# Hybrid decoder layer: five more load slots, four buffers of squares, and an earlier place for the last softmax chain

### Which function is being tuned?

```python
def reference(x, p, norm_g, w_in, ...):
    h = rms_norm(x, norm_g[l])                                # x: (1, 512, 2048)
    proj = jnp.einsum('bsd,de->bse', h, w_in[l])
    q, k, v, g_attn, xr, g_lru, m_attn, m_lru = jnp.split(proj, split_points, axis=-1)
    q, k = rms_norm(q, ...), rms_norm(k, ...)                 # 8 heads of 128
    ya = moba_attention(q, k, v) * jax.nn.silu(g_attn)        # 2 blocks of 256: plain causal attention
    xr = causal_depthwise_conv(xr, conv_w[l], conv_b[l])
    yb = rg_lru(xr, ...) * jax.nn.silu(g_lru)
    ua = ya @ w_up_attn[l]
    ub = yb @ w_up_lru[l]
    merged = jax.nn.sigmoid(m_attn) * ua + jax.nn.sigmoid(m_lru) * ub
    x = x + merged @ w_out[l]
    pg = jax.nn.sigmoid(rms_norm(x, ple_norm_g[l]) @ w_ple_gate[l] + b_ple_gate[l])
    return x + (p[l] @ w_ple[l]) * pg
```

### What does the change do?

Two places of the ring of three serve the x rows, so that the third place's memory (`third`, 2 slots) takes loads from the end of its last unit on. The memory of the keys (`keys`, 2 slots) takes loads after the last scores and until the group `ua` begins, and half of the token buffer `tok` (1 slot) after the turn of `gl`; `ya` is written to `sig` instead. The load of x1 and of the gate biases, which lie where the keys were, waits until the slots there have been used. The squares of x get four buffers, two of them in the memory of `scratch`. The last k_take steps and the last softmax chain (scores, k_root, exp) get a slack of -9 us. The softplus constants are computed later, among the other steps, and the columns of constants are loaded by SyncE ahead of the first slab. Two more slabs of groups stand in the stretch of the softmax (`FILL_SLABS`), and some assumed durations change. The diff without its unchanged lines:

```diff
@@ -66,10 +66,10 @@
-FILL_SLABS = 18
+FILL_SLABS = 20
-PE_LATE = {"gates": 1.5, "scores": 1.5, "probs_turn": 1.5, "q_turn": 1.5, "gl_turn": 1.5}
+PE_LATE = {"rstd": 1.5, "gates": 1.5, "scores": 1.5, "probs_turn": 1.5, "q_turn": 1.5, "gl_turn": 1.5}
@@ -115,9 +115,14 @@
+UNIT_SLABS = PAIR * len(UNITS)
+RING = [i % SPLITS for i in range(UNIT_SLABS)] + [(UNIT_SLABS + i) % 2 for i in range(XT_SLABS)]
+RING_AFTER = [max((j for j in range(i) if RING[j] == RING[i]), default=None) for i in range(len(RING))]
+THIRD_FREE = max(i for i in range(UNIT_SLABS) if RING[i] == 2)
-         ("rows", 2), ("probs", 4), ("ring", 6), ("px", 2), ("qg", 1)]
-RETIRED = {"merged": ("ua", 0), "x1g": ("out", 0)}
+         ("rows", 2), ("probs", 4), ("third", 2), ("keys", 2), ("tok", 1),
+         ("ring", 4), ("px", 2), ("qg", 1)]
+RETIRED = {"merged": ("ua", 0), "keys": ("ua", 0), "x1g": ("out", 0), "tok": ("out", 1)}
@@ -141,14 +146,17 @@
-            step("act", "x_sq", i, 1.07, [("act", "x_hi", i)] + ([("dve", "x_add", i - 2), ("pool", "x_add", i - 2)] if i >= 2
-                                                             else []), 9.0)
-            step("dve", "x_add", i, 1.25 if i else 0.45, [("act", "x_sq", i)] + ([("dve", "x_add", i - 1)] if i else []), 6.0)
-            step("pool", "x_add", i, 1.55 if i else 0.65, [("act", "x_sq", i)] + ([("pool", "x_add", i - 1)] if i else []))
+            step("act", "x_sq", i, 1.07, [("act", "x_hi", i)] + ([("dve", "x_add", i - 4), ("pool", "x_add", i - 4)] if i >= 4
+                                                             else []), 5.0)
+            step("dve", "x_add", i, 0.72 if i else 0.45, [("act", "x_sq", i)] + ([("dve", "x_add", i - 1)] if i else []), 6.0)
+            step("pool", "x_add", i, 1.9 if i else 0.65, [("act", "x_sq", i)] + ([("pool", "x_add", i - 1)] if i else []))
-        step("pool", "softplus", 0, 7.0, [("pool", "x_add", XT_SLABS - 1)], 5.0)
+        step("act", "lam", 0, 0.3, [("act", "x_hi", 0)], 8.0)
+        step("pool", "lam", 0, 0.4, [("act", "lam", 0)])
+        step("dve", "lam", 0, 0.4, [("pool", "lam", 0)], 8.0)
+        step("pool", "softplus", 0, 9.0, [("pool", "x_add", XT_SLABS - 1), ("dve", "lam", 0)], 5.0)
-            used = ("pe", "slab", splits[i - SPLITS]) if i >= SPLITS else None
+            used = ("pe", "slab", splits[RING_AFTER[i]]) if RING_AFTER[i] is not None else None
@@ -179,16 +187,16 @@
-            step("act", "k_take", n, 0.65, [("dve", "k_take", n), before], 1.0)
+            step("act", "k_take", n, 0.65, [("dve", "k_take", n), before], -9.0 if n >= len(K_ORDER) - 2 else 1.0)
-            step("act", "k_root", n, 2.0, [("pe", "scores", n), ("dve", "scores", n - 1) if n else None], 0.0 if last else 3.0)
+            step("act", "k_root", n, 2.0, [("pe", "scores", n), ("dve", "scores", n - 1) if n else None], -9.0 if last else 3.0)
-                 0.0 if last else 4.0)
-            step("act", "exp", n, 2.3, [("dve", "scores", n)], 0.0 if last else 3.0)
-            step("dve", "exp", n, 1.0, [("act", "exp", n)], 0.0 if last else 2.0)
+                 -9.0 if last else 4.0)
+            step("act", "exp", n, 2.3, [("dve", "scores", n)], -9.0 if last else 3.0)
+            step("dve", "exp", n, 1.0, [("act", "exp", n)], -9.0 if last else 2.0)
@@ -204,7 +212,8 @@
-                step("act", "take", g, 0.7 if name in ("ple", "q") else 1.5, [ends[g], ("dve", "root", 0)], 4.0)
+                step("act", "take", g, 0.7 if name in ("ple", "q") else 1.5, [ends[g], ("dve", "root", 0)],
+                     0.0 if name in ("ma", "ple") else 4.0)
@@ -288,6 +297,8 @@
+                 "third": ("pe", "slab", [s for s in self.plan if s[0] == "unit"][THIRD_FREE]),
+                 "keys": ("pe", "scores", QUAD - 1), "tok": ("pe", "gl_turn", 0),
@@ -454,8 +465,10 @@
-X1_AT = next(i for i, what in enumerate(STEPS.loads) if what[0] != "x" and
-             STEPS.start["dma", "load", what] > STEPS.end["pe", "probs_turn", QUAD - 1] + 8.0)
+X1_AT = next(i for i, what in enumerate(STEPS.loads) if what[0] != "x" and STEPS.start["dma", "load", what] >
+             max(STEPS.end["pe", "slab", STEPS.last_in["keys", h]] for h in range(2)) + 3.0)
+assert STEPS.start["dma", "load", STEPS.loads[X1_AT]] + 8.0 < STEPS.start["dve", "take", GROUP_OF["out", 0]]
...
@@ -527,7 +543,8 @@
-        x_sq = soft_stages
+        x_sq = [soft_stages[:, 0, :], soft_stages[:, 1, :]] + [
+            scratch[:, 2 * i:2 * i + 2, :].rearrange("p a n -> p (a n)") for i in range(2)]
@@ -545,6 +562,8 @@
+        with nc.sbuf_tensor("tok_stage", [P, SLAB], F32) as tok_stage:
+            pass
@@ -581,10 +600,10 @@
-            if area in ("merged", "x1g", "own", "qg", "heads"):
+            if area in ("merged", "x1g", "own", "qg", "heads", "tok"):
-                        "heads": heads_stage}[area][:, :]
-            return {"rows": row_stages, "stage": stage, "late": late_stages, "probs": probs_stages, "ring": ring_stages,
+                        "heads": heads_stage, "tok": tok_stage}[area][:, :]
+            return {"third": third_stages, "keys": key_stages, "rows": row_stages, "stage": stage, "late": late_stages, "probs": probs_stages, "ring": ring_stages,
@@ -661,6 +680,7 @@
+            sy.dma_start(cols[:, :], cols_in).then_inc(cols_loaded, 16)
@@ -668,6 +688,12 @@
+                    if area == "third":
+                        sy.wait_ge(slab_used, SPLIT_SLABS[THIRD_FREE] + 1)
+                    if area == "keys":
+                        sy.wait_ge(scored, QUAD)
+                    if area == "tok":
+                        sy.wait_ge(turned, max(TURN_NO["q_turn", 0], TURN_NO["gl_turn", 0]) + 1)
@@ -707,7 +733,8 @@
-                    sy.wait_ge(scored, QUAD)
+                    for h in range(2):
+                        wait_freed(sy, LOADS[LAST_LOAD["keys", h]][1])
@@ -745,11 +772,9 @@
-            pool.wait_ge(lam_exp, 1)
-            pool.tensor_scalar(den, z, 2.0, None, ALU.add).then_inc(lam_den, 1)
-                part = x_sq[:, i % 2, 0:SEQ]
+                part = x_sq[i % 4][:, 0:SEQ]
@@ -783,6 +808,9 @@
+                    if name == "lam":
+                        pool.wait_ge(lam_exp, 1)
+                        pool.tensor_scalar(den, z, 2.0, None, ALU.add).then_inc(lam_den, 1)
...
@@ -973,7 +1001,7 @@
-                        turn(name, n, tok[:, 0, :])
+                        turn(name, n, sig[:, :])
@@ -992,9 +1020,9 @@
-                if at >= SPLITS:
-                    sc.wait_ge(slab_used, SPLIT_SLABS[at - SPLITS] + 1)
-                sc.copy(w_hi[:, at % SPLITS, :], slot(LOAD_OF["w", w])).then_inc(w_hi_ready, 1)
+                if RING_AFTER[at] is not None:
+                    sc.wait_ge(slab_used, SPLIT_SLABS[RING_AFTER[at]] + 1)
+                sc.copy(w_hi[:, RING[at], :], slot(LOAD_OF["w", w])).then_inc(w_hi_ready, 1)
@@ -1015,17 +1043,14 @@
-                if i >= 2:
-                    sc.wait_ge(x_added, i - 1)
-                    sc.wait_ge(x_added_odd, i - 1)
-                sc.activation(x_sq[:, i % 2, :], slot(LOAD_OF["x", i]), ACT.Square).then_inc(x_squared, 1)
-            sc.dma_start(cols[:, :], cols_in).then_inc(cols_loaded, 16)
+                if i >= 4:
+                    sc.wait_ge(x_added, i - 3)
+                    sc.wait_ge(x_added_odd, i - 3)
+                sc.activation(x_sq[i % 4], slot(LOAD_OF["x", i]), ACT.Square).then_inc(x_squared, 1)
-            sc.wait_ge(mag_ready, 1)
-            sc.activation(softplus[:, 2, :], softplus[:, 1, :], ACT.Exp, scale=-1.0).then_inc(lam_exp, 1)
@@ -1033,6 +1058,9 @@
+                    if name == "lam":
+                        sc.wait_ge(mag_ready, 1)
+                        sc.activation(softplus[:, 2, :], softplus[:, 1, :], ACT.Exp, scale=-1.0).then_inc(lam_exp, 1)
...
@@ -1186,9 +1214,6 @@
-            dve.wait_ge(lam_den, 1)
-            dve.reciprocal(mag, den).then_inc(lam_inv, 1)
-            dve.tensor_tensor(qk_gain[:, :], cols[:, C_QG:C_QG + 1], cols[:, C_KG:C_KG + 1], ALU.mult).then_inc(gain_ready, 1)
@@ -1196,6 +1221,10 @@
+                    if name == "lam":
+                        dve.wait_ge(lam_den, 1)
+                        dve.reciprocal(mag, den).then_inc(lam_inv, 1)
+                        dve.tensor_tensor(qk_gain[:, :], cols[:, C_QG:C_QG + 1], cols[:, C_KG:C_KG + 1], ALU.mult).then_inc(gain_ready, 1)
@@ -1249,7 +1278,7 @@
-                        dve.tensor_tensor(tok[:, 0, :], v_acc[:, :], ga[:, :], ALU.mult).then_inc(ya_ready, 1)
+                        dve.tensor_tensor(sig[:, :], v_acc[:, :], ga[:, :], ALU.mult).then_inc(ya_ready, 1)
@@ -1278,8 +1307,7 @@
-                                wait_kept(dve, ("ya_turn", 0))
-                                wait_kept(dve, ("gl_turn", 0))
+                                wait_freed(dve, LOADS[LAST_LOAD["tok", 0]][1])
```

(9 more changed lines are left out.)

### What did one profiled run look like?

One profiled execution on the slowest core, in us unless ns is written; L12 is line 12 of the kernel. 1 busy time (PEld: TensorE's weight loads), 2 busy tenths in 40 slices (PEclk: granted clock), 3 DMA queues, 4 the chain that ended last, 5 costly groups with the idle time before them and its releaser, 6 DMA issues.

```text
span 497.5 us, 6698 instructions; the slowest of 8 cores (486.9 to 497.5 us)
## 1 busy us (share of the span) xinstructions
PE 468.7 (94%) x2233; PEld 273.4 (55%) x2233; DVE 187.2 (38%) x221; ACT 180.5 (36%) x228; POOL 53.6 (11%) x81
## 2 busy tenths in 40 slices
PE   5997999999899999999999999989999999999774
PEld 5675465665456555555655578625888863333110
DVE  2866737754776353235112602563111011011102
ACT  4753255566567618123115212372332110001100
POOL 1126621223122202000000000000000000000000
PEclk9999899999999999999999999999999999999999
DMA  7999499998978899999999999889999869999994
GB/s 200 323 258 348 161 307 328 304 282 275 308 239 283 267 320 262 321 339 342 309 323 344 341 303 293 297 259 332 342 324 337 296 186 290 338 351 310 338 336 189
DMA packets 42384, 148.14 MB, mean 298 GB/s; under 512 B 4848, under 2 KB 6256, under 8 KB 42352
## 3 DMA queue, kind: packets, MB, share of 16 engines
q1 hardware_dynamic: 41344, 146.88, 90.5%
q10 hardware_dynamic: 1008, 0.84, 0.7%
HBM read 147.18 MB, written 0.52 MB: 297 GB/s over the span
## 4 chain that ended last, share of the span: by engine, by line
PE 75%; DMA 9%; DVE 5%; issue 3%; SPq 3%; ACT 3%; POOL 2%; DVEq 0%; ACTq 0%; POOLq 0%
PE bank L819 31%; PE bank L809 9%; PE bank L810 9%; PE bank L811 9%; DMA stage<-w_slabs 5%; DMA ring_stages<-w_slabs 3%; PE bank L831 3%; PE bank L844 3%; PE bank L832 3%; PE bank L833 3%; SPq L703 2%; PE bank L859 1%; POOL k_area L757 1%; PE bank L941 1%; DVE rows_area L1321 1%
## 5 line engine op out<-in xcount | busy, mean ns | idle before, releaser
L809 PE MATMUL bank<-act,w_hl 128*128 128x512 f32 x256 | 104.4, 408 | 4.6 <-DVE w_hl L1165 2.5
L810 PE MATMUL bank<-act,w_hl 128*128 128x512 f32 x256 | 100.5, 392 | 0.0
L811 PE MATMUL bank<-act,w_hl 128*128 128x512 f32 x256 | 100.3, 392 | 0.0
L819 PE MATMUL bank<-stage,x_own 128*64 128x512 f32 x392 | 89.4, 597 | 0.0
L809 PEld LDWEIGHTS bank<-act,w_hl 128*128 128x128 f32 x256 | 48.3, 189 | 33.6 <-issue 24.4
L1150 DVE TENSOR_TENSOR w_hl<-stage,w_hl 128x1024 fp32r<-128x1024 f32 x28 | 34.7, 1239 | 75.5 <-ACT w_hl L997 75.3
L997 ACT CAST w_hl<-stage 128x1024 fp32r<-128x1024 f32 x28 | 29.2, 1044 | 86.1 <-DMA stage<-w_slabs 65.9
L819 PEld LDWEIGHTS bank<-stage,x_own 128*64 128x64 f32 x392 | 26.4, 136 | 51.6 <-issue 51.6
L811 PEld LDWEIGHTS bank<-act,w_hl 128*128 128x128 f32 x256 | 48.5, 189 | 10.5
L810 PEld LDWEIGHTS bank<-act,w_hl 128*128 128x128 f32 x256 | 48.5, 189 | 9.6 <-issue 0.5
L1138 ACT ACTIVATE px<-bank,cols 128x512 f32<-128x512 f32 x16 | 11.0, 688 | 43.9 <-PE bank L833 43.9
(11 more groups left out here) (228 smaller groups left out, 547.1 us busy)
## 6 DMA issues: line engine op xcount, KB each, us to landing
stage<-w_slabs SPq DMA_DIRECT2D x163, 512.0 KB, 9.3
lru_stages<-w_slabs SPq DMA_DIRECT2D x34, 512.0 KB, 13.8
late_stages<-w_slabs SPq DMA_DIRECT2D x21, 512.0 KB, 17.5
ring_stages<-w_slabs SPq DMA_DIRECT2D x11, 512.0 KB, 16.8
probs_stages<-w_slabs SPq DMA_DIRECT2D x8, 512.0 KB, 14.2
stage<-xT SPq DMA_DIRECT2D x7, 512.0 KB, 14.9
heads_stage<-w_slabs SPq DMA_DIRECT2D x6, 512.0 KB, 14.3
late_stages<-x_rows SPq DMA_DIRECT2D x5, 512.0 KB, 10.5
```

The source lines that it names most:

```text
L809: pe.matmul(dst, hi, act[:, k, 0, :], start=k == 0, stop=False)
L810: pe.matmul(dst, hi, act[:, k, 1, :], start=False, stop=False)
L811: mm = pe.matmul(dst, lo, act[:, k, 0, :], start=False, stop=k == KC - 1)
L819: mm = pe.matmul(dst[a * OWN:(a + 1) * OWN, :], own, slab[:, a * SEQ:(a + 1) * SEQ], start=k == 0, stop=last)
```

### How fast was the old version?

| | |
|---|---|
| time, median of 3 runs | 498.79 us (498.58 to 499.82) |
| the profiled execution's own time | 499.02 us |
| its span on the slowest core (core 0) | 497.5 us; the other cores 486.9 to 495.5 us |
| busy: TensorE | 468.7 us, 94% |
| busy: VectorE, ScalarE, GpSimd | 187.2, 180.5, 53.6 us |
| DMA | 148.14 MB, mean 298 GB/s |
| chain that ended last: TensorE, DMA | 75%, 9% |
| mean granted TensorE clock, core 0 | 0.992 |

### What did the forecast say?

TensorE was taken to set the pace up to about 405 us, the DMA engines behind that; 4.6 + 2.2 - 1.5 = 5.3 us of gain gave 493.5 us, range 489.5 to 498.0.

### Faster or slower?

Slower: a run takes 1.0% more time than it did.

The changed kernel took 504.08 us (median of 8 runs, 501.76 to 507.03), the kernel before 499.06 us beside it (8 runs, 497.70 to 500.76): a ratio of 1.0104, 95% interval 1.0078 to 1.0131. The span of the profiled execution rose from 497.5 to 503.9 us on the slowest core.

What follows compares the result with a forecast made beforehand.

Steps and rivals of the forecast that it cites:

- a shorter tail: Behind 405 us, five more slots filled earlier shorten the tail by net 4.6 us, inside TensorE's idle 7.6 us there.
- two old waits of TensorE: Before 405 us, waits of 2.3 us for sums of squares and 2.1 us at the last softmax chain return 2.2 us.
- new waits: Estimated 1.5 us off for constants loaded ahead of the first slab, changed order, and the two-place ring at the x rows.
- the rival: Recomputed orders delay a gate or softmax step before 405 us, x1 load holds up the tail's queue: 501 us; slower 0.11.
- Five more slots bring 7.7 us of loads ahead of the tail: Five slots hold 2.62 MB, 7.7 us at 341 GB/s, landed before 405 us in 10.7 us of free DMA time.
- The moved bytes cost 3.1 us: Load of x1 and gate biases, 1.05 MB, moves from the middle into the tail and costs 3.1 us there.

### Why was the prediction wrong?

It forecast 493.5 us, 1.1% faster; the kernel became 1.0% slower. It rested on a sum of three terms: 4.6 us from a shorter tail (the end, from about 405 us on, where the DMA engines set the pace), 2.2 us from two old waits of TensorE, less 1.5 us for new waits. The step that failed worst is the last term: one new wait, with the clock that fell in it, cost 5.8 us. The first term came to 1.7 us, the second to nothing that can be seen.

**The main cause, which was only named as the rival.** The whole order of every engine is computed anew from assumed durations, and the changed numbers turned two neighbours on VectorE and ScalarE: the take of the second key unit (VectorE's copy out of the bank in which TensorE finished it) went behind the split of a weight slab into its high and low part. The slab landed some 15 us later than the plan said (planned 205.6 us; ScalarE waited for it until 220.9), 12.4 us of it because its load was issued at 205.1 and not at 192.7 us. So the take began at 223.2 instead of 215.4 us. The first scores waited for it, TensorE stood for 4.9 us (these times are of core 0), and the mean time between the takes of the first two key units rose from 16.5 to 22.3 us. Two kernels show it. With the take put back ahead of the split, and nothing else touched, the changed kernel measured 0.9990 of the kernel before (0.9959 to 1.0021), where the changed kernel has 1.0104; TensorE did not stand at all over 210 to 250 us, on any core. With the take put behind the split in the kernel before, and nothing else touched, that became 1.25% slower (1.0092 to 1.0157). The prediction put the price of all new waits at 1.5 us and gave slower a chance of 0.11. Its rival, called the strongest way to the other side, had this mechanism, a softmax step that comes late before 405 us; the other half of that rival, a tail held up by the load of x1, did not come, as the tail became shorter. Which of the changed numbers turned the two steps was not tried. And the repair alone only brings the kernel back to the time before: that the forecast 5.3 us do not appear then has the reasons below.

**TensorE's clock adds to it.** TensorE stood still from 220.0 us. The granted clock was 1.00 up to 222 us, the upper of its two levels of 2.4 and 1.2 GHz, and 0.50, the lower, from 223 to 229 us; in the kernel before it was 1.00 from 220 to 230 us. TensorE went on at 224.9 us and worked at the lower level until 229 us: some 2 us lost, an estimate from these times. The four matmuls of the key sums took 1.98 us there and 1.01 us where they come again, as the chain of waits of the changed kernel has them:

```profile
224.94 1.98 PE bank L990 x4
...
319.67 1.01 PE bank L990 x4
```

The Trainium skill, page "Advanced Engine Details and Errata", section "Clock Domains", states that the array's clock is gated to 1.2 GHz when it is idle. The trace agrees: the clock fell while TensorE stood.

**"Five more slots bring 7.7 us of loads ahead of the tail": only three were full when it began.** The two slots in the keys' memory held one slab each, issued at 334.5 us and used before 402 us, and were given up before the tail: the diff retires them as the group `ua` begins. A slot shortens a tail that is bound by loads only if it is full when the tail begins. The other three were, and three are worth 3 x 0.524 MB at 341 GB/s = 4.6 us, an estimate.

**"The moved bytes cost 3.1 us": this fits.** The load of x1 and the gate biases went from 355 to 416 us. So the net comes to 4.6 - 3.1 = 1.5 us and not 4.6; the traces show the tail 1.7 us shorter (84.7 against 86.4 us). With the take repaired, the keys' two slots left out and x1 loaded early, the tail was 81.6 us, 4.8 us shorter than before, and the kernel 0.9% faster (0.9912, 0.9878 to 0.9945). With the take repaired alone the tail was 85.3 us. So the keys' slots, together with the late load that they force, were a loss of 3.7 us: to hold one slab each, both used before the tail, they made 1.05 MB wait until the DMA engines had no time to spare. The slots alone and the late load alone were not measured apart.

**"Half of two old waits, 2.2 us, come back": not to be seen.** TensorE's wait for the sums of squares (2.3 us) is gone, but the first unit behind it is not taken earlier: at 54.6 us before and 55.8 us after in the mean of the cores. On the way TensorE waits 2.8 us for the high and low parts of x, 1.1 us before. Behind the last softmax chain 2.1 us of wait became 0.4 + 1.0, and the waits at the gates' matmuls grew from 1.8 to 4.6 us. From the start to the first key unit the changed kernel took 197.0 us in the mean, the kernel before 195.1 in one profile and 197.1 in the profile of the kernel before with its take put behind the split, which is the same program up to there: no gain, and no loss that can be told from the spread. Which part of the new start took the 2.3 us back was not tried alone.

**A first reading of the trace that fell.** The load queue of the changed kernel stands still from 191.7 to 199.6 us for a slot, and that looked like the cause of the late slab. But the slab was issued at 205.1 us, and at 205.7 in the kernel before; and with the order repaired and the same loads in the same slots TensorE does not wait for it.

### To carry to other kernels

When a change feeds a schedule that is computed from assumed durations, compare the two orders engine by engine, and look for a step on the critical path that went behind one which waits for a DMA: such a neighbour hands the plan's error on to the critical path, here 8.6 us of idle VectorE for two steps planned 1.2 us apart. A slot for loads ahead of time counts for a tail that is bound by loads only if it is full when the tail begins, and whatever it pushes back is to be booked at the price of the stretch in which it lands. A wait that goes from the list is not a gain until the next mark in the trace comes earlier.

### What did the runs show of the hardware?

VectorE did not go around a step that could not start: it idled 8.61 us behind the split of a slab that had not landed, with the take of a bank that TensorE had finished next in its order. The Trainium skill, page "PSUM — Partial Sum Buffer", section "Engine vs sequencer instructions", calls the queues of ScalarE, VectorE and GpSimd strict FIFO; the trace agrees. The landing is far from the issue, and not equally far for all slots: slabs for `lru_stages`, issued six together at 204 to 207 us, landed 14.6 us after their issue in the median, those for `stage` 9.5 us. That the loads queued ahead make the difference is likely and was not tried. The plan had allowed 12.9 us for the slab of this case, which took 15.6 us. From the list of DMA issues of the changed kernel (count, KB each, median us from issue to landing):

```profile
stage<-w_slabs SPq DMA_DIRECT2D x157, 512.0 KB, 9.5
lru_stages<-w_slabs SPq DMA_DIRECT2D x32, 512.0 KB, 14.6
```
